# Pick weights and last gate multiplied in as expert results leave PSUM, and other places for the conditioning sums

**Profile.** How to read it: one execution, slowest core, us unless ns; L and a number is a source line. 1 busy time by engine, 2 the same in 40 slices (tenths; PEclk the granted TensorE clock), 3 DMA queues, 4 the chain that set the end, 5 groups by cost and what they waited for, 6 DMA issues and landing times.

```text
span 1522.7 us, 18722 instructions
## 1 busy us (share of the span) xinstructions
PE 1346.3 (88%) x6907; PEld 1148.3 (75%) x6908; DVE 885.7 (58%) x820; ACT 659.4 (43%) x649; POOL 500.1 (33%) x348
## 2 busy tenths in 40 slices
PE   6698789699999999898999972989999999999990
PEld 6567578478888878776688852969899898988970
DVE  4777364645344344437564543567675767678685
ACT  3362222332232312124723243556665656666563
POOL 1608880537888738892000004000000000000004
PEclk7699888799999999998999985999999999999995
DMA  9524452337788935552132046688877777999764
GB/s 339 169 85 157 139 165 76 97 92 220 248 236 266 253 105 177 158 177 89 65 102 83 1 166 227 200 273 293 284 262 255 259 263 243 337 325 336 271 210 170
DMA packets 219452, 299.68 MB, mean 197 GB/s; under 512 B 5677, under 2 KB 177957, under 8 KB 219413
## 3 DMA queue, kind: packets, MB, share of 16 engines
q1 hardware_dynamic: 198768, 222.31, 44.6%
q0 software_dynamic: 20224, 76.72, 15.5%
q10 hardware_dynamic: 420, 0.13, 0.0%
HBM read 271.87 MB, written 27.26 MB: 196 GB/s over the span
## 4 chain that ended last, share of the span: by engine, by line
PE 55%; POOL 24%; issue 10%; DVE 6%; ACT 2%; DMA 2%; POOLq 1%; ACTq 0%; DVEq 0%
PE banks L1573 11%; PE banks L1856 11%; PE banks L1574 10%; PE banks L1575 10%; POOL mod_buf L515 9%; POOL mod_buf L516 7%; PE banks L1858 4%; POOL mod_buf L521 2%; POOL mod_acc L522 2%; POOL mod_acc L519 2%; PE banks L1879 2%; PE banks L1880 2%; PE banks L1600 1%; DVE h_lo L1104 1%; POOL h_sorted L583 1%
## 5 line engine op out<-in xcount | busy, mean ns | idle before, releaser
L1442 DVE TENSOR_TENSOR e_lo<-e_raw,e_hi 128x3072 fp32r<-128x3072 f32 (+1 forms) x99 | 305.9, 3095 | 92.6 <-ACT e_hi L901 92.6
L1573 PE MATMUL banks<-h_hi,w_hi 128*128 128x512 f32 x672 | 274.2, 408 | 25.0 <-DVE h_lo L1104 14.4
L1040 DVE TENSOR_TENSOR w_lo<-raw,w_hi 128x2048 fp32r<-128x2048 f32 (+1 forms) x66 | 185.5, 2811 | 145.5 <-ACT w_hi L656 144.4
L1574 PE MATMUL banks<-h_lo,w_hi 128*128 128x512 f32 x672 | 268.8, 400 | 0.0
L1575 PE MATMUL banks<-h_hi,w_lo 128*128 128x512 f32 x672 | 268.2, 399 | 0.0
L901 ACT ACTIVATE e_hi<-e_raw 128x3072 fp32r<-128x3072 f32 (+1 forms) x99 | 251.8, 2560 | 17.4 <-PE banks L1880 14.9
L1856 PE MATMUL banks<-ht,e_hi 128*128 128x320 f32 x880 | 229.0, 348 | 1.2 <-DVE ht L1437 1.2
L656 ACT ACTIVATE w_hi<-raw 128x2048 fp32r<-128x2048 f32 (+1 forms) x66 | 117.4, 1779 | 215.4 <-PE banks L1575 195.8
L1858 PE MATMUL banks<-ht,e_lo 128*128 128x160 f32 x880 | 208.6, 237 | 0.0
L1573 PEld LDWEIGHTS banks<-h_hi,w_hi 128*128 128x128 f32 x672 | 131.1, 195 | 56.6 <-DVE w_lo L1040 11.5
L515 POOL TENSOR_TENSOR mod_buf<-mod_buf,silu_c 128x1536 f32<-128x1536 f32 x52 | 154.2, 2966 | 55.9 <-DVE w_lo L1040 46.9
(11 more groups left out here) (266 smaller groups left out, 2207.5 us busy)
## 6 DMA issues: line engine op xcount, KB each, us to landing
e_raw<-in_exp_w SPq DMA_DIRECT2D x68, 1536.0 KB, 6.8
mod_buf<-in_ffn_mod_w POOLq DMA_DIRECT2D x32, 768.0 KB, 5.0
raw<-in_dense_w SPq DMA_DIRECT2D x44, 512.0 KB, 5.2
raw<-in_w_in SPq DMA_DIRECT2D x20, 1024.0 KB, 5.1
e_raw<-in_exp_w SPq DMA_DIRECT2D x16, 1280.0 KB, 5.8
e_raw<-in_exp_w SPq DMA_DIRECT2D x16, 1024.0 KB, 7.5
mod_buf<-in_mix_mod_w POOLq DMA_DIRECT2D x20, 768.0 KB, 7.9
raw<-in_dense_w SPq DMA_DIRECT2D x16, 704.0 KB, 4.6
```

Source lines behind the costliest of these rows:

```text
L1040: nc.vector.tensor_tensor(w_lo[:, s, 0:n], raw[:, s, 0:n], w_hi[:, s % 2, 0:n].bitcast(F32), ALU.subtract).then_inc(lo_done, 1)
L1442: nc.vector.tensor_tensor(e_lo[:, j % RAWS, 0:E_SIZE[j]], e_raw[:, j % RAWS, 0:E_SIZE[j]], e_hi[:, j % HIS, 0:E_SIZE[j]].bitcast(F32), ALU ...
L1573: nc.tensor.matmul(ps, hi, x_hi, start=start, stop=False)
L1574: nc.tensor.matmul(ps, hi, x_lo, start=False, stop=False)
```

**Timings so far.**

| what | value |
|---|---|
| time, median of 3 runs | 1524.74 us (1522.77 to 1526.0) |
| the profiled execution, time | 1524.23 us |
| its span | 1522.7 us |
| busy: TensorE, VectorE, ScalarE, GpSimd | 88%, 58%, 43%, 33% |
| mean granted TensorE clock | 0.921 |
| VectorE, add of a 128 x 1024 slice to x (L1557) | 1.21 us |
| ScalarE, square of a slice and reading of its sum (L999) | 1.06 + 0.19 us |
| ScalarE, root (L1001) | 0.29 us |
| VectorE, reciprocal (L1546), norm of a slice (L1547, alone) | 0.15 us, 1.28 us |
| ScalarE, copy of a 128 x 512 PSUM bank to y_rows (L944) | 0.60 us |

**Computes.**

```python
def adaln(c, w_mod, b_mod):
    m = jax.nn.silu(c) @ w_mod + b_mod
    shift, scale, gate = jnp.split(m, 3, axis=-1)
...
    for l in range(DEPTH):                               # x: 512 x 1024
        shift, scale, gate = adaln(c, mix_mod_w[l], mix_mod_b[l])
        h = rms_norm(x, mix_norm[l]) * (1.0 + scale) + shift
        y = hybrid_mixer(h, ...)      # w_in 1024 x 2560, conv, gated scan, group norms, w_out 1024 x 1024
        x = x + gate * y
        shift, scale, gate = adaln(c, ffn_mod_w[l], ffn_mod_b[l])
        h = rms_norm(x, ffn_norm[l]) * (1.0 + scale) + shift
        f = swiglu(h, ...) if l % 2 == 0 else moe_swiglu(h, ...)
        x = x + gate * f
    return rms_norm(x, final_norm)

def moe_swiglu(h, w_router, b_router, w1, w3, w2):
    vals, idx = lax.top_k(logits, 2)
    wts = jax.nn.softmax(vals, axis=-1)
    ...                                                  # out = sum of weight * expert(t)
```

**Modification.** The sums of layer 0's mixer stand elsewhere: six behind the units 1, 3, 4, 5, 7 and 8, one behind the first two units of w_out, one behind its third. The gate of the mixer is finished earlier on VectorE (ahead of the second group norm). The pick weights are scattered into DRAM in sorted order, and each trip loads those of its block. VectorE multiplies a trip's results by weight and gate row as they leave PSUM, in place of ScalarE's copy. The rows of gate and final norm are loaded by broadcast from DRAM, the gate through a small DRAM buffer, in place of diagonal matrices, matmuls and copies. At the end VectorE adds the two picks and adds the result to x; ScalarE's weighing and GpSimd's product with the gate are gone.

```diff
+    MIX_SUMS = [1, 3, 4, 5, 7, 8]
...
+            pool.dma_start(w_sorted.ap().rearrange("(p r) o -> p (r o)", p=HD),
+                           zeros[:, 0:HROWS // HD]).then_inc(zeros_stored, 16)
...
+            pool.wait_ge(tok_read, 4 * TT)
+            load_rows(0)
+            pool.dma_start(gate_d.ap().rearrange("o (k p) -> p (o k)", p=P), mods[:, 3, 2 * K:3 * K],
+                           allow_slow_non_contiguous=True).then_inc(gate_stored, 16)
+            pool.wait_ge(pick_ready, 1)
+            for a in range(TT):
+                for which in range(2):
+                    pool.indirect_dma_start(
+                        out=w_sorted.ap(), out_offset=bass.IndirectOffsetOnAxis(ap=slots_i[:, which, a:a + 1], axis=0),
+                        in_=pick_w[:, which, a:a + 1], in_offset=None).then_inc(w_stored, 16)
+            def load_weights(i):
+                pool.dma_start(w_col[:], ws_v[0:P, bass.ds(i, 1)]).then_inc(weights_in, 16)
+                pool.dma_start(w_tail[0:WT], ws_v[P:W, bass.ds(i, 1)]).then_inc(weights_in, 16)
+            pool.wait_ge(gate_stored, 16)
+            pool.dma_start(gate_row[:], gate_d.ap().to_broadcast([P, D])).then_inc(row_ready, 16)
+            pool.dma_start(gain_row[:], final_norm.rearrange("(o d) -> o d", o=1).to_broadcast([P, D])).then_inc(row_ready, 16)
+            pool.wait_ge(w_stored, 16 * 2 * TT)
             pool.sem_inc(y_free, 1)
-            pool.wait_ge(tok_read, 4 * TT)
             trips = pool.value_load(table[0:1, 2, 0:1], min_val=1, max_val=MAX_TRIPS)
-            load_rows(0)
             with pool.Fori(0, trips) as i:
                 pool.wait_ge(ht_turned, i * 3 + 3)
                 load_rows(i + 1)
+                load_weights(i)
...
-            pool.wait_ge(row_ready, 2)
-            for a in range(TT):
-                pool.wait_ge(mix_done, a + 1)
-                nc.gpsimd.tensor_tensor(picked[:, a, 0], picked[:, a, 0], gate_row[:], ALU.mult).then_inc(gated, 1)
...
-                    nc.scalar.activation(y_rows[:, 0, HALF * h:HALF * h + HALF], banks[:, 6 + h], ACT.Copy).then_inc(y_read, 1)
...
-            def weigh(a):
-                act.wait_ge(picked_in[a], 32)
-                nc.scalar.activation(picked[:, a, 0], picked[:, a, 0], ACT.Identity,
-                                     scale=pick_w[:, 0, a:a + 1]).then_inc(weighed, 1)
...
+                def weigh(h):
+                    used(2 * EG + 2 * h + 1)
+                    if h == 0:
+                        dve.wait_ge(y_free, i + 1)
+                        dve.wait_ge(weights_in, i * 32 + 32)
+                        dve.wait_ge(row_ready, 32)
+                    half = slice(HALF * h, HALF * h + HALF)
+                    nc.vector.scalar_tensor_tensor(out=y_rows[:, 0, half], in0=banks[:, 6 + h], scalar=w_col[:, 0:1],
+                                                   in1=gate_row[:, half], op0=ALU.mult, op1=ALU.mult).then_inc(y_read, 1)
                 def add_tail(h):
+                    half = slice(HALF * h, HALF * h + HALF)
                     dve.wait_ge(tail_moved, i * 2 + (h + 1))
-                    nc.vector.tensor_tensor(y_tail[0:WT, 0, HALF * h:HALF * h + HALF], banks[0:WT, (2, 5)[h]], y_moved[0:WT],
-                                            ALU.add).then_inc(tail_read, 1)
+                    nc.vector.tensor_tensor(y_moved[0:WT], banks[0:WT, (2, 5)[h]], y_moved[0:WT],
+                                            ALU.add).then_inc(tail_added, 1)
+                    dve.wait_ge(tail_added, i * 2 + (h + 1))
+                    nc.vector.scalar_tensor_tensor(out=y_tail[0:WT, 0, half], in0=y_moved[0:WT], scalar=w_tail[0:WT, 0:1],
+                                                   in1=gate_row[0:WT, half], op0=ALU.mult, op1=ALU.mult).then_inc(tail_read, 1)
...
-                    if tail and j == 9:
-                        add_tail(0)
+                    if j == 9:
+                        weigh(0)
+                        if tail:
+                            add_tail(0)
+                weigh(1)
...
-            def add_second(a):
-                dve.wait_ge(weighed, a + 1)
-                nc.vector.scalar_tensor_tensor(out=picked[:, a, 0], in0=picked[:, a, 1], scalar=pick_w[:, 1, a:a + 1],
-                                               in1=picked[:, a, 0], op0=ALU.mult, op1=ALU.add).then_inc(mix_done, 1)
-            def add_stream(a):
-                dve.wait_ge(gated, a + 1)
+            def add_picks(a):
+                dve.wait_ge(picked_in[a], 32)
+                nc.vector.tensor_tensor(picked[:, a, 0], picked[:, a, 0], picked[:, a, 1], ALU.add).then_inc(picks_added, 1)
+                dve.wait_ge(picks_added, a + 1)
                 nc.vector.tensor_tensor(x_tok[:, a], x_tok[:, a], picked[:, a, 0], ALU.add).then_inc(xo_ready, 1)
-            dve.wait_ge(row_ready, 4)
-            for step in range(TT + 3):
+            for step in range(TT + 1):
                 if step < TT:
-                    add_second(step)
-                if 0 <= step - 2 < TT:
-                    add_stream(step - 2)
-                if 0 <= step - 3 < TT:
-                    last_norm(step - 3)
+                    add_picks(step)
+                if step >= 1:
+                    last_norm(step - 1)
...
-                    if l == 0 and u >= 2:
-                        mod_sum(FIRST + u - 2)
+                    if l == 0 and u in MIX_SUMS:
+                        mod_sum(FIRST + MIX_SUMS.index(u))
...
                 for i in range(2):
                     block_of_unit(w0 + 1, i, 2 + i, y_hi, y_lo, range(J, K))
+                if l == 0:
+                    mod_sum(FIRST + 6)
                 for u in range(2, WOUT_U):
...
                         block_of_unit(w0 + u, i, 2 * (u % 2) + i, y_hi, y_lo)
+                    if l == 0 and u == 2:
+                        mod_sum(FIRST + 7)
```

More of the change, by code:

```diff
@@ L185, in trunk_kernel @@
         assert first_at[3] >= area + 3 * 4 * K * T + 4 * 2 * J * P and first_at[5] + 4 * K * MC <= nc.sbuf_usable_end
-        ZEROS = 4 * MG
+        ZEROS = 4 * MG + 1
         assert HROWS % (HD * MG) == 0 and (HROWS - E * W) % (HD // 2 * MG) == 0
@@ L205, in trunk_kernel @@
         y_moved = place("y_moved", [P, HALF])
+        gate_row = place("gate_row", [P, D])
+        gain_row = place("gain_row", [P, D])
+        w_col = place("w_col", [P, 1])
+        w_tail = place("w_tail", [P, 1])
         xt_at = mods_end
@@ L228, in trunk_kernel @@
         picked = at("picked", [P, TT, 2, D], F32, raw_at)
-        gate_row = at("gate_row", [P, D], F32, raw_at + 32 * D)
-        gain_row = at("gain_row", [P, D], F32, raw_at + 36 * D)
-        diag = at("diag", [P, 2, K, P], F32, raw_at + 40 * D)
         mix = at("mix", [P, TT, D], F32, raw_at + 48 * D)
@@ L239, in trunk_kernel @@
         y_sorted = nc.dram_tensor("y_sorted", (HROWS, D), F32)
+        w_sorted = nc.dram_tensor("w_sorted", (HROWS, 1), F32)
+        gate_d = nc.dram_tensor("gate_d", (1, D), F32)
         banks = ctx.enter_context(nc.psum_tensor("banks", [P, 8, 512], F32))
@@ L343, in trunk_kernel @@
         tail_moved = sem("tail_moved")
+        tail_added = sem("tail_added")
         tail_read = sem("tail_read")
@@ L347, in trunk_kernel @@
         trips_over = sem("trips_over")
-        diag_ready = sem("diag_ready")
-        row_done = sem("row_done")
         row_ready = sem("row_ready")
+        gate_stored = sem("gate_stored")
+        pick_ready = sem("pick_ready")
+        w_stored = sem("w_stored")
+        weights_in = sem("weights_in")
         picked_in = [sem(f"picked_in{a}") for a in range(TT)]
-        weighed = sem("weighed")
-        mix_done = sem("mix_done")
-        gated = sem("gated")
+        picks_added = sem("picks_added")
         xo_ready = sem("xo_ready")
@@ L372, in trunk_kernel @@
         ys_v = y_sorted.ap().rearrange("(t w) d -> w t d", w=W)
+        ws_v = w_sorted.ap().rearrange("(t w) o -> w (t o)", w=W)
         FH = FB // 2
@@ L938, in at_split, with move_tail @@
                                              ACT.Copy).then_inc(at_hi_done, 1)
[L940 to L943, removed]
-                    nc.scalar.activation(y_rows[:, 0, HALF * h:HALF * h + HALF], banks[:, 6 + h], ACT.Copy).then_inc(y_read, 1)
+                def move_tail(h):
                     if tail:
+                        used(2 * EG + 2 * h + 1)
                         if h:
@@ L968, in trip @@
                     if j == 9:
-                        y_copy(0)
-                y_copy(1)
+                        move_tail(0)
+                move_tail(1)
                 if not tail:
@@ L1002, in root @@
                                      scale=1.0 / D).then_inc(oroot_ready, 1)
[L1004 to L1008, removed]
+            nc.scalar.activation(mix[:, 0, 0:1], eps[:], ACT.Sqrt).then_inc(table_in, 1)
             act.wait_ge(table_in, 1)
@@ L1070, in gate_finish @@
             def gate_finish(m):
```

(7 more changed lines are left out.)

**Effect.** Change in run time: -1.6%.

After the change the kernel takes 1500.8 us (median of 4 runs, 1498.88 to 1503.5) against 1525.37 us before it: ratio 0.9836, 95% interval 0.9806 to 0.9866. That is 24.6 us less. The profiled execution has a span of 1499.2 us against 1522.7.

A forecast was written before the change was run, and what follows sets the result against it. Layer 0's mixer, where TensorE stops at sums over GpSimd's products, and the end were taken to bound the kernel where the change acts. 1524.7 - 22 (mixer) - 8 (end) + 1 (trips) = 1496 us, range 1482 to 1508.

The forecast's parts named there:

- The ceiling: Layer 0's mixer, last gate matmuls to second group norm's sums: 122.9 us against layer 1's 91.6, so at most 31.3 us.
- The step that failed: Layer 0's mixer: with 6 us of wait left and 3 us for sums and slips, 22 us are gained.
- The named wait: Layer 0's mixer: the sum behind unit 5 waits some 6 us for GpSimd, until 151.
- The sums' order in time: Layer 0's mixer: first sum about 94 us, behind unit 3 about 122, unit 4 133, unit 5 151.
- The last four: Layer 0's mixer: the last four sums find GpSimd at or ahead of TensorE.
- The end: Last picked rows to last norm's end: 8.7 us saved, about 1 us lost to a longer tail, 8 us gained.
- The trips: Expert trips: VectorE's added work, 1.5 us or about 2.3 in tail trips, is mostly hidden; 1 us lost in all.
- The way to a slower kernel: Trips: VectorE splits expert weights too late, 4 us in each of 8; mixer gives little: 1530 us; slower: 0.04.
- the term of the mixer: Layer 0's mixer: 22 us gained by the sums' new places.

**Why the direction and the range held, and why the mixer gave half.**

The kernel got 24.6 us faster (1525.4 to 1500.8 us). The main cause is the new places of the conditioning sums in layer 0's mixer, behind which TensorE waits less for GpSimd: with these alone the kernel took 1509.4 us, 15.8 less. The rest comes from the shorter end, where GpSimd's product and ScalarE's weighing are gone: the time from the last expert matmul to the end of the last norm fell by 8.8 us, and with these parts alone the kernel took 1513.2 us, 12.1 less, of which its trace shows 8.7 in the end. The forecast was 1496 us, made of 22 us in the mixer, 8 at the end and a loss of 1 in the trips.

- The ceiling was right: at most 31.3 us were said to be had in layer 0's mixer, the difference between both layers' mixers up to the second group norm. With GpSimd's products cut to a twelfth, and all sums in place, layer 0's mixer took 147.2 us from the last gate matmuls (behind unit 2 of w_in) to the next norm, in place of 179.1 before: 31.9 us. So GpSimd's work held the mixer, and the seven sums' own matmuls in the stretch cost 4.1 us.
- The step that failed is the sentence that 6 us of wait are left, with 3 us for sums and slips, so that 22 us are gained. The stretch gave 10.2 us, 179.1 to 168.9. The named wait, behind unit 5, was near the forecast: 7.69 us for 6. But the sum took all of the 31.3 us but 9 as gained, where only 18.9 us of it was TensorE waiting for GpSimd; after the change this was 8.2. All waits of TensorE in the stretch went from 25.6 to 18.2 us, 7.3 less. Its products of 512 columns took 2.2 us less (135.0 to 132.8, counted from start to start) and the conditioning sums 1.6 less (one of the eight now stands ahead of the stretch), the group norm's sums of squares 1.0 more. Together these are 10.1 of the 10.2 us.
- What was left out shows against the run with short products, 21.7 us below. TensorE's waits are 18.2 us against 7.3, the 512-column products 132.8 against 125.5, the sums of squares 9.7 against 7.1 and the conditioning sums 5.0 against 4.1: 11.0, 7.3, 2.5 and 0.9 us. Part of the waits is VectorE's: GpSimd's multiply drew out a subtraction from 0.69 to 3.44 us, and TensorE stood 4.33 us ahead of w_out; with GpSimd's eighth group held back it stood 1.55 us. The slower products are the clock: after the 7.69 us wait TensorE ran at 1.2 GHz for 6 us, its matmuls 0.43 us apart and not 0.227. Not all of this follows a wait: from 190.6 to 195.4 us TensorE ran at 1.2 GHz behind 32 matmuls of 2 columns each, with no wait before them.
- How much the clock takes differs from execution to execution. With the sums' places alone, and the same waits, the same stretch took 164.4 us: 14.7 less than before, with 129.0 us for the 512-column products. So the mixer gave 10 to 15 us, and of the 21.7 us some 4 may be this spread.
- The sums' order in time was near: forecast 94, 122, 133, 151 us, measured 92.7, 122.8, 134.5, 154.1. The last four were to find GpSimd ready, and three did; the last waited 0.53 us.
- The end was right in its size: 8 us forecast after the longer tail, 8.8 measured. Its path was another. The forecast counted from the arrival of the last slice's rows (1502.43 before), but the chain that ended last ran through the third slice, whose rows were there at 1499.91, and then through VectorE's operations beside GpSimd's product: 2.98, 3.36 and 3.18 us, each 1.28 us where it ran alone, 5.7 us more in all. The change takes GpSimd out of the end; how much of the 8.8 us this is by itself was not tested. After it, the last slice did not wait for its rows either, but for VectorE, which spent 3.8 us on a slice; from that slice's first add to the end were 5.5 us, where 7 were forecast.
- The trips were right: 1 us forecast as a loss, 1.0 us in the trace, and 0.6 us shorter with the new weighing alone. VectorE was busy for 16.0 us more in the eight trips (371.4 to 387.4), made three units ahead of TensorE, and nearly all of it was hidden. The way to a slower kernel, VectorE splitting the expert weights too late, did not come about.
- Not foreseen were 5.5 us between mixer and trips, where the program changes only in that the first rows' load is issued earlier: 3.2 up to layer 1's mixer, 1.6 in it, 0.6 behind it. TensorE's own busy time fell there from 586.5 to 582.7 us with the same matmuls, which points to the clock: in layer 1's mixer, for one, TensorE ran at 1.2 GHz for 3.8 us behind the gate matmuls before the change, and not after it. With the sums' places alone 4.7 us came as well, and a busy time of 582.5 us; with the sums in their old places 1.7 us, and 586.6. Why the clock differs here was not found; it stays open how much of this is spread.

The range would have held without these 5.5 us too, at about 1506 us. That the time came within 5 us of the forecast is luck: the term of the mixer was 12 us too large, and gains that nobody had forecast made up for half of it.

**What to carry to other kernels.**

Where an engine in order stops for a slower helper, price more than the waits: add what the helper does to its neighbours (here a VectorE subtraction grew from 0.69 to 3.44 us), and the lower clock behind every longer wait of TensorE (in this mixer every one of 3.9 us or more). And do not take a difference between two stages for waiting: of the 31.3 us here 18.9 were. Moving the hand-over points frees only the time in which the helper itself stood; here its first stand fell from 43.4 to 25.3 us, and then new stands of 13.5 and 31.8 us came. A run with the helper's work cut to a fraction, and all synchronisation kept, tells how much there is to gain by less work rather than by another order: here 21.7 us more, some 4 of them perhaps spread.

**What the runs showed of the hardware.**

In these traces VectorE operations with both input tensors in SBUF wait for a GpSimd operation that is under way, to its end. The accumulation of squares, 128 x 512, took 0.69 us with GpSimd still and 3.24 us over its multiply, which ran from 252.33 to 256.40. The profile shows this as a longer operation and not as a wait. Nine such subtractions and accumulations between 205 and 278 us were drawn out, and every one ended 0.55 to 0.56 us after a GpSimd operation did. It goes the other way too: that multiply took 4.07 us, and 2.76 us alone, as a split of VectorE had begun at 251.50 and ran until 253.79. A residual update of the same size that reads one operand from PSUM took 0.74 us in the midst of a GpSimd addition (268.30 to 270.48). Rows of the kernel after, VectorE and then GpSimd:

```profile
249.10 0.69 DVE L1090 TENSOR_TENSOR tmp_a<-tmp_a,tmp_b 128x512 f32<-128x512 f32 x1 [0.76 <-ACT tmp_b L711]
...
251.50 2.29 DVE L1048 TENSOR_TENSOR w_lo<-raw,w_hi 128x2048 fp32r<-128x2048 f32 x1
253.71 3.24 DVE L1090 TENSOR_TENSOR tmp_a<-tmp_a,tmp_b 128x512 f32<-128x512 f32 x1
...
268.69 0.74 DVE L1124 SCALAR_TENSOR_TENSOR xT<-banks,mods,xT 128x512 f32<-128x512 f32 x1
```

```profile
252.33 4.07 POOL L523 TENSOR_TENSOR mod_buf<-mod_buf,silu_c 128x1536 f32<-128x1536 f32 x1
...
268.30 2.18 POOL L524 TENSOR_TENSOR mod_buf<-mod_buf 128x768 f32<-128x768 f32 x1
```

The Trainium skill, "SBUF — State Buffer", section "Who interferes with whom", has this as a rule: a VectorE instruction with two SBUF inputs contends with a GpSimd instruction that reads SBUF, for a port pair that is an exclusive lock; the order of issue decides who blocks. The rows agree as to the lock. The order can't be read from the recorded starts: the subtraction of 3.44 us is recorded at 212.80, 0.12 us ahead of the multiply that it waited for. With the eighth group held back, so that GpSimd was still, the same subtraction took 0.69 us.
